# Scan decays in a bidirectional hybrid layer: exponents from bf16 products of split cumulative sums instead of f32 segment sums

## Chip, cores and metric

The kernel runs on the 8 cores of one Trainium2 chip, one launch, no exchange between cores. Each core has one half of the sequence of one batch element; the second half's core works on the reversed sequence. The metric is the device time of the slowest core in microseconds, smaller is better.

## What is computed

One layer: a modulated RMS norm and one input projection, differential attention beside a bidirectional Mamba-2 scan, the output projection, then a gated MLP with a convolution. The change lies in the scan (chunks of 128 positions, 8 heads, both directions):

```
a_cs     = cumsum(a)                                # a = dt * A, for each head, within a chunk
decay_in = exp(a_cs[l] - a_cs[s]) for s <= l, else 0
y_diag   = einsum('bclgn,bcsgn->bgcls', C, B) * decay_in @ (x * dt)
y_off    = C @ H_prev * exp(a_cs)                   # H: state carried from chunk to chunk
y        = y_forward + y_backward + skip; gated by silu(z), group RMS norm
```

For the backward direction the sum and the mask are mirrored (s >= l).

## The kernel before

Stages follow one another: `front` (norm, keys and values of the other half, convolutions, step sizes dt), `ssd` (scan, with the projections k, v, q, z of the own half woven in), `attention`, `oproj`, `ffn`. Between front and ssd stands a barrier; attention starts when the scan's last values are stored. Each engine has its own instruction list in a fixed order written by hand; semaphores tie them together. Waits are in order: what stands behind a waiting instruction of an engine waits too.

`ssd` has 16 chunks. The backward part has 15 steps k = 0 to 14 (chunks 15 to 1). In each, TensorE runs two or three projection entries (`pe_ent`, eight products of 512 columns for a k, v or q block; one for a rotation, "rot") and one state product (`pe_state`, line 1178); VectorE updates Hb (`dve_h`), ScalarE stores it as bf16 (Hbb). The forward part has 16 steps ci = 0 to 15. TensorE in a step: `pe_out(ci)` (lines 1207, 1208, then 1212, 1215), first half of the segment sums of chunk ci+2, the small products C B of chunk ci+2 (`pe_cb`, line 1195), the first q entry, the z product (`pe_z`, line 1045), second segment half, transposes of the finished chunk (`pe_tr`), state product, further q entries. q entries: step 0 a one-column one and a full one; 1 a one-column one; 2, 10, 13 two full ones; 3, 4, 6, 7, 9, 11, 14 one; 5 a rotation and one; 8 one and a rotation; 12 and 15 a rotation.

Segment sums (`pe_seg`): for four heads at a time, PSUM bank 0 gets SL x Yf + SU x Yb, where SL and SU are strict triangles of ones and Yf, Yb (f32, 128 x 8 x 128) are the triangles TU, TL times `a`. `dve_yf` makes Yf on VectorE, `pool_yb` makes Yb on GpSimd. The result holds the exponent of both directions at once: below the diagonal one, above it the other. `act_exp` exponentiates it into Eb (bf16). The bank is single, so a half waits for the exponential of the half before it. `dve_w` (lines 1357 to 1366) multiplies C B by the masks TU and TL (cbm), makes xdt, and multiplies Eb by cbm into Wm, for both directions. ScalarE in a step: entry copies, exponential of the first half, Silu of z (`act_z`), bf16 copy of Hf (`act_hfb`), exponential of the second half, copy of the transposed output (`act_ssm`), squares, logarithm and exponential of the norm (`act_finish`). Exponential and Silu lie in different table sets.

GpSimd also sums the rotated keys (`pool_ent`, krst) and, behind its 15 backward steps, issues the DMA that overwrites wA, the k weights, by the q weights (line 1466). SyncE stores k, q (rings of three buffers, `kst`) and v (ring of four, `vst`) blocks in the order of the entries and reads the rotation tables.

`front` computes the inclusive sums of `a` in each chunk as its first of three products in `pe_ec` and keeps only their exponentials (EC).

## Time and profile before

| | us |
|---|---|
| median of 3 runs | 1792.25 (1791.58 to 1798.35) |
| profiled execution, own time | 1790.94 |
| its span, slowest core (3) | 1789.7 |
| spans of the 8 cores | 1772.7 to 1789.7 |
| granted clock of TensorE, mean by core | 0.963 to 0.970 |
| TensorE busy / VectorE / ScalarE / GpSimd | 91% / 50% / 59% / 9% |
| share of TensorE in the chain that ended last | 79% |

The span counts from the first to the last instruction of the core. Busy shares are over the whole span with its five stages; a stage has its own. Records of matmuls overlap: a record of 0.38 us is followed by the next after 0.216 us. A few records are missing from the trace.

### The profile page before, as it was taken

How to read it: one execution, taken by the hardware profiler on the slowest of the kernel's cores; microseconds unless marked ns; L12 is line 12 of the kernel's file. 1: busy time of each engine (PE TensorE's matmuls, PEld its weight loads, DVE VectorE, ACT ScalarE, POOL GpSimd, SP SyncE). 2: the span in 40 equal slices, each digit the busy share in tenths (PEclk: the TensorE clock that was granted, in tenths of full speed). 3: DMA queues.
4: the chain of work that ended last, by engine and by line, in shares of the span. 5: the costliest groups of instructions: out<-in, count | busy, mean ns of one | idle time of the engine just before them, and what ended most of it. 6: DMA issues, size and time to landing. Idle time of an engine off the chain costs nothing.

```text
span 1789.7 us, 26752 instructions; the slowest of 8 cores (1772.7 to 1789.7 us)
## 1 busy us (share of the span) xinstructions
PE 1621.7 (91%) x9443; PEld 704.4 (39%) x9443; DVE 898.8 (50%) x1404; ACT 1047.7 (59%) x1419; POOL 163.5 (9%) x178
## 2 busy tenths in 40 slices
PE   4799899897777679999999999997899999999998
PEld 1466555443333312222223322244554444444443
DVE  1234467757887814445542232255545554456544
ACT  0345577544654579999998899952344541354511
POOL 0000010011111100000000000000023320022200
PEclk8799999999998989999999999998999999999999
DMA  9945255132000076342311100136369992387722
...
DMA packets 191203, 160.87 MB, mean 90 GB/s; under 512 B 119154, under 2 KB 166898, under 8 KB 190563
## 3 DMA queue, kind: packets, MB, share of 16 engines
...
## 4 chain that ended last, share of the span: by engine, by line
PE 79%; DVE 7%; ACT 4%; issue 4%; DMA 3%; SPq 1%; POOL 0%; DVEq 0%; ACTq 0%; POOLq 0%
PE ps L1701 15%; PE ps L1662 9%; PE ps L2226 9%; PE ps L2207 9%; PE ps L2215 8%; PE ps L158 5%; PE ps L1709 5%; PE ps L453 4%; PE ps L1034 3%; DMA wabh<-w_ada 2%; PE ps L1979 2%; PE ps L431 2%; PE ps L415 1%; PE ps L1027 1%; PE ps L1187 1%
## 5 line engine op out<-in xcount | busy, mean ns | idle before, releaser
L1749 ACT ACTIVATE PT<-ps 128x1024 bf16<-128x1024 f32 x512 | 499.5, 1020 | 37.6 <-PE ps L1662 14.9
L1701 PE MATMUL ps<-PT,vA 128*128 128x512 bf16 x1024 | 313.1, 385 | 1.5
L1662 PE MATMUL ps<-qT,kT 64*128 64x512 bf16 x1024 | 200.6, 389 | 5.8 <-DVE y L1448 4.4
L2207 PE MATMUL ps<-h2T,wgb 128*128 128x512 bf16 (+1 forms) x880 | 163.3, 336 | 1.9 <-DVEq L65 1.1
L2226 PE MATMUL ps<-wfob,actT 128*128 128x512 bf16 x704 | 153.8, 382 | 7.5 <-DVE actT L2277 7.5
L2215 PE MATMUL ps<-h2T,wub 128*128 128x512 bf16 x704 | 159.1, 379 | 0.0
L1662 PEld LDWEIGHTS ps<-qT,kT 64*128 64x128 bf16 x1024 | 49.1, 93 | 173.3 <-issue 173.3
L2247 ACT ACTIVATE facc<-facc 128x1024 f32<-128x1024 f32 x44 | 46.5, 1057 | 116.5 <-DVE facc L2266 116.5
L2207 PEld LDWEIGHTS ps<-h2T,wgb 128*128 128x128 bf16 x880 | 76.1, 97 | 91.2 <-issue 4.1
L2226 PEld LDWEIGHTS ps<-wfob,actT 128*128 128x128 bf16 x704 | 69.1, 98 | 92.1 <-issue 10.5
L1701 PEld LDWEIGHTS ps<-PT,vA 128*128 128x128 bf16 x1024 | 59.7, 97 | 114.9 <-issue 114.9
L1709 PE MATMUL ps<-PT,ones_b 128*32 128x512 bf16 x1024 | 102.4, 390 | 0.0
L2215 PEld LDWEIGHTS ps<-h2T,wub 128*128 128x128 bf16 x704 | 67.0, 98 | 78.1 <-issue 0.4
L2253 ACT ACTIVATE fraw<-ot 128x1024 f32<-128x1024 f32 x16 | 16.9, 1058 | 132.5 <-DVE ot L2288 132.5
L2277 DVE TENSOR_TENSOR actT<-ps,facc 128x512 bf16<-128x512 f32 x88 | 56.7, 686 | 45.6 <-ACT facc L2247 45.6
L2240 ACT ACTIVATE fraw<-ps 128x512 f32<-128x512 f32 (+1 forms) x110 | 53.2, 506 | 41.2 <-PE ps L2207 41.2
L2264 DVE SCALAR_TENSOR_TENSOR facc<-fraw,pc,facc 128x1024 f32<-128x1024 f32 x44 | 56.4, 1281 | 39.3 <-ACT facc L2245 39.3
L1034 PE MATMUL ps<-hTw,wA 128*128 128x512 bf16 x256 | 65.5, 408 | 7.5 <-DVEq L65 7.5
L1709 PEld LDWEIGHTS ps<-PT,ones_b 128*32 128x32 bf16 x1024 | 26.2, 92 | 109.0 <-issue 109.0
L1772 DVE SCALAR_TENSOR_TENSOR adas<-wab,cact,adas 128x256 f32<-128x256 f32 x128 | 61.8, 483 | 11.7
L1830 DVE COPY dsum<-ps 96x512 f32<-96x512 f32 x16 | 11.0, 686 | 112.9 <-PE ps L1645 112.9
L2168 POOL DMA_DIRECT2D wgb<-w_ffn_in x42 | 37.1, 884 | 293.3 <-PE ps L2215 282.7
...
## 6 DMA issues: line engine op xcount, KB each, us to landing
wab<-w_ada SPq DMA_DIRECT2D x18, 1024.0 KB, 9.9
...
```

Source lines behind the costliest of these rows:

```text
L158: ins = pe.matmul(c.pb[n.banks[kc % 4]][:, i * 128:(i + 1) * 128], lhsT=src(4 * gi + i)[:, kc * 128:(kc + 1) * 128], rhs=n.dg[(4 * gi + i) ...
L453: ins = pe.matmul(bank(k)[:, 0:c1 - c0], lhsT=wxb[u % 3][:, kc, :], rhs=src[:, kc, c0:c1], start=kc == 0, stop=kc == 7)
L1034: ins = pe.matmul(b[:, :], lhsT=wA[:, kc, ch * 128:(ch + 1) * 128], rhs=hTw[:, kc, g * 512:(g + 1) * 512], start=kc == 0, stop=kc == 7)
L1662: ins = pe.matmul(pb[2 * (n % 2) + sub][:, :], lhsT=kT[prt, h, kt * 128:(kt + 1) * 128], rhs=qT[prt, h, qg * 512:(qg + 1) * 512], start=Tr ...
L1701: ins = pe.matmul(bank(sub, u)[:, :], lhsT=vA[:, kt, h * 128:(h + 1) * 128], rhs=PT[i % NPT][:, sub * 512:(sub + 1) * 512], start=kt == 0, ...
L1709: ins = pe.matmul(bank(2, u)[32 * k:32 * k + 32, :], lhsT=ones_b[:, 0:32], rhs=src, start=kt == 1, stop=kt == 31)
L1749: act.activation(out=PT[n % NPT][:], in_=ps[:, b:b + 1024], func=AF.Exp, scale=0.125)._wait_ge(sc_ok.s, sc_ok.at(n)).then_inc(pt_ok.s, 1)
L1772: dve.scalar_tensor_tensor(out=cols, in0=wab[i % 2][:, kc, :], scalar=c.cact[:, kc:kc + 1], in1=cols, op0=ALU.mult, op1=ALU.add).then_inc( ...
L2207: ins = pe.matmul(pb[k % 2][:, 0:r1 - r0], lhsT=wgb[wj][:, kc, :], rhs=h2T[:, kc, t0 - 1 + r0:t0 - 1 + r1], start=kc == 0, stop=kc == 7)
L2215: ins = pe.matmul(pb[2 + ug][:, :], lhsT=wub[wj][:, kc, :], rhs=h2T[:, kc, t0 + ug * 512:t0 + (ug + 1) * 512], start=kc == 0, stop=kc == 7)
L2226: ins = pe.matmul(pb[4 + hf + 2 * (t % 2)][:, :], lhsT=actT[:, j, ti * 128:(ti + 1) * 128], rhs=wfob[:, j, hf * 512:(hf + 1) * 512], start ...
L2277: dve.tensor_tensor(out=actT[:, j, ug * 512:(ug + 1) * 512], in0=pb[2 + ug][:, :], in1=acc[aj][:, ug * 512:(ug + 1) * 512], op=ALU.mult)._ ...
```

## The change

For each direction the cumulative sums within a chunk, which front has in PSUM, are copied to `dta1` (f32, 128 positions x 16 chunks x 8 heads). At the start of `ssd`, VectorE splits each into three bf16 parts whose sum is the f32 value (`dve_parts`), TensorE transposes the six tiles, VectorE copies them to SBUF and SyncE writes them to DRAM (`cst_d`). From there SyncE reads for each chunk (`sp_rows`) three rows into R and 24 rows (three parts x 8 heads) into Lt, at partitions 0 and 32 for the two directions. The other rows of R hold -1 for the own head and 0 for the rest (NEGH), the other rows of Lt hold 1 or 0. One bf16 product Lt x R then gives the difference of two cumulative sums, exactly accumulated in f32; a second product, identity x NEG with NEG repeated for four heads, adds -1e30 where the mask cuts. So a chunk has four pieces of 512 columns (`pe_seg(ci, q)`, q = 2 x half + direction), each followed by its own exponential. Eb has both directions apart, the masked products cbm become one copy cbs, and Yf, Yb and `pool_yb`, `dve_yf` go. Pieces of chunks 0 and 1 move to backward steps 8 to 14, and the order of pieces in a forward step is spread over four places. `Lt` takes the place of `dta1` after the split.

The diff, without lists of semaphores:

```diff
--- before.py
+++ after.py
...
+    c.off_dta1 = m.lo
...
+        pe.wait_ge(cs_cp.s, cs_cp.at(1))
...
+            pe.wait_ge(cs_cp.s, cs_cp.at(0))
...
                 dve_xw(s - 8)
+            if s == 10:
+                dve.wait_ge(dt_ok.s, dt_ok.at(1))
+                for h2 in range(2):
+                    dve.tensor_copy(out=c.dta1[:, h2 * 128:(h2 + 1) * 128], in_=pb[2 - h2][:, 0:128])._wait_ge(ec_ok.s, ec_ok.at(h2)).then_inc(cs_cp.s, 1)
             if s >= 12 and s < NU:
...
-    Yf = m.sb("Yf", [128, 8, 128], F32); Yb = m.sb("Yb", [128, 8, 128], F32)
-    Ebs = [m.sb(f"Eb{i}", [128, 8, 128], BF16) for i in range(2)]
-    cbm = m.sb("cbm", [128, 2, 2, 128], BF16)
+    R = [m.sb(f"segR{i}", [128, 8, 128], BF16) for i in range(2)]
+    NEG = m.sb("neg", [128, 2, 128], BF16)
+    Ebs = [m.sb(f"Eb{i}", [128, 2, 8, 128], BF16) for i in range(2)]
+    cbs = m.sb("cbs", [128, 2, 128], BF16)
...
-    y1s = [m.sb(f"y1{i}", [128, 512], F32) for i in range(2)]; y2 = m.sb("y2", [128, 512], F32)
+    y1s = [m.sb(f"y1{i}", [128, 512], F32) for i in range(2)]
+    csT = nc.alloc_sbuf_tensor_at("csTs", [128, 6, 128], BF16, offset=m.lo)
+    y2 = m.sb("y2", [128, 512], F32)
+    csp = nc.alloc_sbuf_tensor_at("csp", [128, 6, 128], BF16, offset=m.lo)
+    Lt = nc.alloc_sbuf_tensor_at("segL", [128, 2, 2, 128], BF16, offset=c.off_dta1)
...
         for k, (buf, sg) in enumerate(((sing, sin_in), (cosg, cos_in))):
...
+    csv = c.cst_d.rearrange("a (n h) t -> a n h t", h=8)
...
+    def sp_rows(n):
+        if n >= 2:
+            sp.wait_ge(seg_mm.s, seg_mm.at(4 * n - 5))
+        for d in range(2):
+            sp.dma_start(out=R[n % 2][32 * d:32 * d + 3, :, :], in_=csv[3 * d:3 * d + 3, n, :, :]).then_inc(r_in[n % 2].s, 16)
+            sp.dma_start(out=Lt[32 * d + 3:32 * d + 27, n % 2, d, :], in_=csv[3 * d:3 * d + 3, n, :, :]).then_inc(r_in[n % 2].s, 16)
...
     def sp_prog():
         for k in range(2):
...
-        for e in range(NE):
-            sp_ent(e)
+        for k in range(15):
+            for e in bsteps[k]:
+                sp_ent(e)
+            if k == 2:
+                sp.wait_ge(cst_ok.s, cst_ok.at(0))
+                sp.dma_start(out=c.cst_d.rearrange("a p t -> p a t"), in_=csT[:]).then_inc(cst_out.s, 16)
+                sp.wait_ge(cst_out.s, cst_out.at(0))
+                sp.wait_ge(seg_z.s, seg_z.at(6))
+                sp_rows(0); sp_rows(1)
+            if k == 12:
+                sp_rows(2)
+            if k == 14:
+                sp_rows(3)
+        for ci in range(16):
+            for e in fsteps[ci]:
+                sp_ent(e)
+            if ci + 4 < 16:
+                sp_rows(ci + 4)
...
     def dve_xw(n, d, ci):
...
-    def pe_seg(ci, hg):
-        k = 2 * ci + hg
+    def pe_cs():
+        pe.wait_ge(csp_ok.s, csp_ok.at(5))
+        for j in range(6):
+            ins = pe.transpose(out=pbf(0)[:, j * 128:(j + 1) * 128], in_=csp[:, j, :], identity=c.identb)
+        ins.then_inc(cst_mm.s, 1)
...
+    def pe_seg(ci, q):
+        k = 4 * ci + q
+        hg, d = divmod(q, 2)
         if k > 0:
...
-        pe.wait_ge(yf_ok.s, yf_ok.at(ci))
-        pe.wait_ge(yb_ok.s, yb_ok.at(ci))
-        pe.matmul(pb[0][:, :], lhsT=c.SL, rhs=Yf[:, hg * 4:(hg + 1) * 4, :], start=True, stop=False)
-        pe.matmul(pb[0][:, :], lhsT=c.SU, rhs=Yb[:, hg * 4:(hg + 1) * 4, :], start=False, stop=True).then_inc(seg_mm.s, 1)
+        else:
+            pe.wait_ge(cst_ok.s, cst_ok.at(0))
+        if q == 0:
+            pe.wait_ge(r_in[ci % 2].s, r_in[ci % 2].at(4 * (ci // 2) + 3))
+        pe.matmul(pb[0][:, :], lhsT=Lt[:, ci % 2, d, :], rhs=R[ci % 2][:, hg * 4:(hg + 1) * 4, :], start=True, stop=False)
+        pe.matmul(pb[0][:, :], lhsT=c.identb, rhs=NEG[:, d, :].unsqueeze(1).to_broadcast([128, 4, 128]), start=False, stop=True).then_inc(seg_mm.s, 1)
...
     def pe_cb(ci):
...
         if ci > 0:
-            pe.wait_ge(cbm_ok.s, cbm_ok.at(2 * ci - 1))
+            pe.wait_ge(cbm_ok.s, cbm_ok.at(ci - 1))
...
+    segs_b = {8: ((), ((0, 0),)), 9: ((), ((0, 1),)), 10: ((), ((0, 2),)), 11: ((), ((0, 3),)), 12: ((), ((1, 0),)), 13: (((1, 1),), ((1, 2),)), 14: ((), ((1, 3),))}
...
     def pe_prog():
         for k, ci in enumerate(range(15, 0, -1)):
+            for cq in segs_b.get(k, ((), ()))[0]:
+                pe_seg(*cq)
             for e in bsteps[k]:
                 pe_ent(e)
+            if k == 1:
+                pe_cs()
             pe_state(k, ci)
-            if k == 10:
-                pe_seg(0, 0); pe_cb(0); pe_seg(0, 1)
-            if k == 13:
-                pe_seg(1, 0)
+            for cq in segs_b.get(k, ((), ()))[1]:
+                pe_seg(*cq)
+            if k == 9:
+                pe_cb(0)
+            if k == 14:
                 pe_cb(1)
-                pe_seg(1, 1)
...
             for e in fsteps[ci][:1]:
                 pe_ent(e)
+            if ci + 2 < 16:
+                pe_seg(ci + 2, 1)
             pe_z(ci + 1)
             if ci + 2 < 16:
-                pe_seg(ci + 2, 1)
+                pe_seg(ci + 2, 2)
             if ci > 0:
                 pe_tr(ci - 1)
+            if ci + 2 < 16:
+                pe_seg(ci + 2, 3)
             if ci + 1 < 16:
...
             for e in fsteps[ci][1:]:
...
-    def act_exp(ci, hg):
-        if hg == 0 and ci > 1:
+    def act_exp(ci, q):
+        hg, d = divmod(q, 2)
+        if q == 0 and ci > 1:
...
-        act.activation(out=Ebs[ci % 2][:, hg * 4:(hg + 1) * 4, :], in_=pb[0][:, :].rearrange("p (h l) -> p h l", l=128), func=AF.Exp)._wait_ge(
-            seg_mm.s, seg_mm.at(2 * ci + hg)).then_inc(eb_ok.s, 1)
+        act.activation(out=Ebs[ci % 2][:, d, hg * 4:(hg + 1) * 4, :], in_=pb[0][:, :].rearrange("p (h l) -> p h l", l=128), func=AF.Exp)._wait_ge(
+            seg_mm.s, seg_mm.at(4 * ci + q)).then_inc(eb_ok.s, 1)
...
     def act_hfb(ci):
...
         for k, ci in enumerate(range(15, 0, -1)):
+            for cq in segs_b.get(k, ((), ()))[0]:
+                act_exp(*cq)
             for e in bsteps[k]:
...
+            for cq in segs_b.get(k, ((), ()))[1]:
+                act_exp(*cq)
             if k == 10:
-                act_exp(0, 0); act_exp(0, 1)
                 act_hfb(0)
-            if k == 13:
-                act_exp(1, 0); act_exp(1, 1)
         act_z(0)
         for ci in range(16):
+            if ci + 2 < 16:
+                act_exp(ci + 2, 0)
             for e in fsteps[ci][:1]:
...
             if ci + 2 < 16:
-                act_exp(ci + 2, 0)
+                act_exp(ci + 2, 1)
             act_z(ci + 1)
...
             if ci + 2 < 16:
-                act_exp(ci + 2, 1)
+                act_exp(ci + 2, 2)
             if ci > 0:
                 act_ssm(ci - 1)
+            if ci + 2 < 16:
+                act_exp(ci + 2, 3)
             act_finish(ci)
             for e in fsteps[ci][1:]:
...
-    def dve_yf(ci):
-        if ci > 0:
-            dve.wait_ge(seg_mm.s, seg_mm.at(2 * ci - 1))
-        dve.tensor_tensor(out=Yf[:], in0=c.TU.unsqueeze(1).to_broadcast([128, 8, 128]), in1=bc3(aaw[:, 0, ci, :], 8, 128), op=ALU.mult).then_inc(yf_ok.s, 1)
+    def dve_parts():
...
+        for k in range(3):
+            for d in range(2):
+                part = csp[:, 3 * d + k, :]; rest = c.dta1[:, d * 128:(d + 1) * 128]
+                if k > 0:
+                    step(dve.tensor_tensor(out=rest, in0=rest, in1=csp[:, 3 * d + k - 1, :], op=ALU.subtract)._wait_ge(csp_ok.s, csp_ok.at(2 * k - 2 + d)))
+                    dve.wait_ge(st.s, c.nd)
+                dve.tensor_copy(out=part, in_=rest).then_inc(csp_ok.s, 1)
...
+    def dve_csT():
+        dve.tensor_copy(out=csT[:].rearrange("p a t -> p (a t)"), in_=pbf(0)[:, 0:768])._wait_ge(cst_mm.s, cst_mm.at(0)).then_inc(cst_ok.s, 1)
...
     def dve_w(ci):
...
-        dve.wait_ge(cb_mm.s, cb_mm.at(ci))
-        for d, mask in enumerate((c.TU, c.TL)):
-            dve.tensor_tensor(out=cbm[:, :, d, :], in0=pb[2][:, 0:256].rearrange("p (g l) -> p g l", l=128), in1=mask.unsqueeze(1).to_broadcast([128, 2, 128]),
-                              op=ALU.mult).then_inc(cbm_ok.s, 1)
+        dve.tensor_copy(out=cbs[:].rearrange("p g l -> p (g l)"), in_=pb[2][:, 0:256])._wait_ge(cb_mm.s, cb_mm.at(ci)).then_inc(cbm_ok.s, 1)
         if ci >= 2:
...
-        dve.wait_ge(cbm_ok.s, cbm_ok.at(2 * ci + 1))
+        dve.wait_ge(cbm_ok.s, cbm_ok.at(ci))
...
-            dve.wait_ge(eb_ok.s, eb_ok.at(2 * ci + g))
-            dve.tensor_tensor(out=Wm[:, :, g * 4:(g + 1) * 4, :], in0=Ebs[ci % 2][:, g * 4:(g + 1) * 4, :].unsqueeze(1).to_broadcast([128, 2, 4, 128]),
-                              in1=cbm[:, g, :, :].unsqueeze(2).to_broadcast([128, 2, 4, 128]), op=ALU.mult).then_inc(wm.s, 1)
+            dve.wait_ge(eb_ok.s, eb_ok.at(4 * ci + 2 * g + 1))
+            dve.tensor_tensor(out=Wm[:, :, g * 4:(g + 1) * 4, :], in0=Ebs[ci % 2][:, :, g * 4:(g + 1) * 4, :],
+                              in1=cbs[:, g, :].unsqueeze(1).unsqueeze(1).to_broadcast([128, 2, 4, 128]), op=ALU.mult).then_inc(wm.s, 1)
...
     def dve_y(ci):
...
         dve_xw(0, 1, 15)
+        dve_parts()
+        for d, mat in enumerate((c.SL, c.SU)):
+            dve.tensor_scalar(out=NEG[:, d, :], in0=mat, scalar1=-1e30, scalar2=None, op0=ALU.mult).then_inc(seg_z.s, 1)
...
             for e in bsteps[k]:
                 dve_ent(e)
+            if k == 1:
+                dve_csT()
             dve_h(k, 1, ci, Hb)
-            if k == 8:
-                dve_yf(0)
-            if k == 11:
-                dve_yf(1)
             if k == 12:
...
         for ci in range(16):
             dve_h(15 + ci, 0, ci, Hf)
-            if ci + 2 < 16:
-                dve_yf(ci + 2)
             if ci + 1 < 16:
...
-    def pool_yb(ci):
-        if ci > 0:
-            pool.wait_ge(seg_mm.s, seg_mm.at(2 * ci - 1))
-        pool.tensor_tensor(out=Yb[:], in0=c.TL.unsqueeze(1).to_broadcast([128, 8, 128]), in1=bc3(aaw[:, 1, ci, :], 8, 128), op=ALU.mult).then_inc(yb_ok.s, 1)
...
     def pool_prog():
...
-        pool_yb(0)
+        for i in range(2):
+            pool.tensor_copy(out=R[i][:], in_=bc3(pc[:, NEGH:NEGH + 8], 8, 128)).then_inc(seg_z.s, 1)
+        pool.wait_ge(csp_ok.s, csp_ok.at(5))
+        pool.memset(Lt[:], 0.0).then_inc(seg_z.s, 1)
+        pool.wait_ge(seg_z.s, seg_z.at(4))
+        for d in range(2):
+            pool.memset(Lt[32 * d:32 * d + 3, :, d, :], 1.0).then_inc(seg_z.s, 1)
+        pool.wait_ge(seg_z.s, seg_z.at(6))
         for k in range(15):
             for e in bsteps[k]:
                 pool_ent(e)
-            if k == 11:
-                pool_yb(1)
...
         for ci in range(16):
-            if ci + 2 < 16:
-                pool_yb(ci + 2)
             for e in fsteps[ci]:
...
+    c.cst_d = nc.dram_tensor("csT", [6, 128, 128], BF16).ap()
...
+        for base in (0, 32):
+            for r in range(24):
+                pcol[base + 3 + r, NEGH + r % 8] = -1.0
...
```

## Rows read from the trace of the kernel before

**Rows 1.** Timeline of TensorE, line 1212, one pair a chunk: start us, length us, engine, line.
```profile
...
431.01 0.38 PE L1212 MATMUL ps<-Hfb,CT 128*128 128x256 bf16 x2
...
495.86 0.38 PE L1212 MATMUL ps<-Hfb,CT 128*128 128x256 bf16 x2
...
508.33 0.38 PE L1212 MATMUL ps<-Hfb,CT 128*128 128x256 bf16 x2
...
612.99 0.38 PE L1212 MATMUL ps<-Hfb,CT 128*128 128x256 bf16 x2
...
```

**Rows 2.** Windows: from:to, length, busy us (instructions) by engine, granted clock, DMA share, GB/s.
```profile
...
431.00:613.00 182.00, 132.12 (x800) 64.58 (x796) 154.12 (x224) 97.12 (x188) 27.82 (x15) 0.92 0.08 20
...
443.00:445.00 2.00, 0.00 (x0) 0.03 (x1) 2.00 (x3) 0.86 (x4) 0.00 (x0) 0.92 0.00 0
445.00:447.00 2.00, 2.00 (x3) 0.97 (x4) 2.00 (x4) 0.00 (x0) 0.00 (x0) 0.50 0.00 0
...
```

**Rows 3.** Timeline of one forward step, all engines.
```profile
...
450.15 1.89 PE L1045 MATMUL ps<-wz,hTw 128*128 128x512 bf16 x8
...
450.85 0.59 ACT L1281 ACTIVATE Eb<-ps 128x512 bf16<-128x512 f32 x1
...
451.46 1.28 ACT L1078 ACT_TABLE_LOAD   x1
...
452.75 0.60 ACT L1078 ACTIVATE sz<-ps 128x512 f32<-128x512 f32 x1
...
453.88 1.28 ACT L1281 ACT_TABLE_LOAD   x1
...
453.91 1.89 POOL L1454 TENSOR_TENSOR Yb<-cm,aaw 128x1024 f32<-128x1024 f32 x1 [13.03 <-PE ps L1188]
...
453.97 2.38 DVE L1167 TENSOR_TENSOR Hf<-Hf,EC 128x512 f32<-128x512 f32 x1 [1.51 <-ACT Hfb L1290]
...
455.18 0.60 ACT L1281 ACTIVATE Eb<-ps 128x512 bf16<-128x512 f32 x1
...
456.51 0.38 PE L1178 MATMUL ps<-xw,B_tok 128*128 128x256 bf16 x2 [2.53 <-ACT ssmT L1309]
...
```

**Rows 4.** Groups of instructions from 431 to 613 us, as in the page's part 5.
```profile
...
L1187 PE MATMUL ps<-Yf,cm 128*128 128x512 f32 x52 | 29.5, 651 | 18.8 <-DVE Yf L1349 15.5 <-POOL Yb L1454 3.3
L1188 PE MATMUL ps<-Yb,cm 128*128 128x512 f32 x52 | 29.4, 651 | 0.0
...
L1167 DVE TENSOR_TENSOR Hf<-Hf,EC 128x512 f32<-128x512 f32 x14 | 19.8, 1411 | 7.9 <-ACT Hfb L1290 7.9
...
L1349 DVE TENSOR_TENSOR Yf<-cm,aaw 128x1024 f32<-128x1024 f32 x13 | 16.1, 1240 | 0.0
...
L1357 DVE TENSOR_TENSOR cbm<-ps,cm 128x256 bf16<-128x256 f32 x28 | 10.5, 416 | 0.0
...
```

**Rows 5.** Timeline of VectorE, last product of two chunks that follow each other.
```profile
...
441.53 0.69 DVE L1385 TENSOR_TENSOR y<-y,sz 128x512 f32<-128x512 f32 x1
...
451.77 0.69 DVE L1385 TENSOR_TENSOR y<-y,sz 128x512 f32<-128x512 f32 x1
...
```

**Rows 6.** Timeline of the backward part and the turn to the forward steps.
```profile
...
338.22 2.19 DVE L1401 TENSOR_TENSOR dw<-dtw,EC 128x128 f32<-128x128 f32 x2 [0.21 <-DVEq L65]
...
390.75 1.10 PE L1187 MATMUL ps<-Yf,cm 128*128 128x512 f32 x2 [0.92 <-ACT Eb L1281]
...
408.45 0.94 POOL L1466 DMA_DIRECT2D wA<-w_in  x1
...
409.68 1.21 PE L1187 MATMUL ps<-Yf,cm 128*128 128x512 f32 x2 [3.41 <-ACT Eb L1281]
...
423.09 0.94 PE L1031 MATMUL ps<-hTw,wA 128*128 128x1 bf16 x32
...
```

**Rows 7.** DMA issues from 330 to 650 us: KB each, median us to landing.
```profile
...
vs<-svst SPq DMA_DIRECT2D x16, 128.0 KB, 5.4
...
wA<-w_in POOLq DMA_DIRECT2D x1, 1024.0 KB, 14.0
...
```

13 lines of the change are left out of this document (7 added, 6 removed).

## Prediction

> **What bounds the kernel now.** I started from the shares of waits and of the chain that ended last. Of the 1789.7 us span the scan stage takes the stretch from about 338 to 640 us; nothing of the change lies behind it, and attention starts when the stage's last stores are made, so what the stage gains or loses goes through to the end whole. I then cut the stage at the first "out" products of the chunks (line 1212, one pair for each chunk). From chunk 1 to chunk 14, the 13 forward steps 1 to 13, it takes 612.99 - 431.01 = 182.0 us [rows 1], 14.0 us a step. In that stretch TensorE and VectorE are both busy for most but not all of the time [rows 2], so neither is simply full; I read the timeline of one step to see which chain closes.
>
> That chain is [rows 3]: the z product starts on TensorE at 450.15; ScalarE must first finish the exponential of the previous half (450.85), load the Silu table (451.46, 1.28 us), apply Silu (452.75), copy Hf, load the exponential's table again (453.88) and take the second exponential (455.18), then copy the transposed output; only then may TensorE start the next state product (456.51), which is 6.36 us after the z product started. Then come any remaining projections and the next step. The other part of a step is TensorE's own: the out products 1.3, a segment pair, two small products, one projection of eight products (1.73 us by their spacing), the z product. Twice in each step the segment sums take 1.72 us: four passes of 0.43 us issued one after another for 512 f32 columns (their records, 0.59 us each, overlap) [rows 4]. They also wait for Yf: 15.5 us over the 13 steps, and once 3.3 us for Yb [rows 4]. A step with one full projection and little disturbance takes 508.33 - 495.86 = 12.47 us [rows 1]. VectorE needs, undisturbed, 451.77 - 441.53 = 10.24 us a step [rows 5]; but where it runs beside GpSimd's Yb a 0.68 us product becomes 2.38 us (453.97 against Yb at 453.91 [rows 3]), and its mean over the 14 is 1.41 us [rows 4].
>
> **The sum, forward steps.** Removed from TensorE: four f32 segment halves, 2 x 1.72 = 3.44 us a step. Added: four pieces of two bf16 products of 512 columns. The rate of such products is 0.216 us each (eight take 1.73), so 0.43 us a piece, 1.73 us a step. No row shows a product whose moving operand repeats one block four times (the mask NEG) or whose stationary tile is mostly zeros; bounds are 0.216 us and the old 0.86 us a product. It is nearest in kind to the bf16 projections, and I take 0.216. What was one chained exponential is now four: exp 0 and exp 1 before the z product, exp 2 and exp 3 behind it, all through one PSUM bank. Each piece waits for the exponential of the one before it.
>
> A new step with one full projection, from the start of out: out 1.3, piece 0 0.45, small product 0.12, projection 1.73, piece 1 0.45, so z starts at 4.05. On ScalarE the projection's copy ends 0.27 us behind z's start, exp 1 at 0.87 (before, the Silu table load started 1.31 behind z's start [rows 3]). From there by the same rows: load to Silu 1.29, Silu and Hf copy 1.13, load 1.30, exp 2 0.60: 5.19. Piece 3 then takes 0.1 + 0.43, and the state product starts at 5.8 instead of 6.36. ScalarE takes exp 3 and the squares beside the next out. Step: 4.05 + 5.8 + 0.22 = 10.07 us, against 12.47. What hid is told by the same chain: piece 2 and the transposes lie inside ScalarE's chain, at nothing; were that cover gone, 0.43 us a step.
>
> The order of table sets stays (exponential, Silu, exponential), so two loads a step, none added. ScalarE then does about 8.5 us a step: two loads 2.6, four exponentials 2.2, Silu, Hf and the transposed copy 1.6, squares and root 1.6, a projection 0.5. VectorE loses Yf (1.24, of which 1.14 is pitch) and one of two cbm products (0.42 [rows 4]); the remaining one is a copy of the same 256 f32 columns, taken at the same 0.33 pitch: 10.24 - 1.14 - 0.33 = 8.8 us, 9.4 with a rope product. Wm is the same 1024 bf16 elements. Both stay below 10.07, which is why the TensorE-ScalarE chain is the one I count with, and the waits on Yf and Yb end.
>
> Steps 1 to 13 hold: six single ones (60.4); three with two projections, 11.8 each (35.4); step 5 (rotation and one) 10.8; step 8 10.4; step 12 (rotation alone) 9.2; step 1 (one column) 9.3, VectorE's. Sum 135.6 us. Before, the same count with 12.47, 14.2, 12.7, 12.8, 11.0, 11.3 gives 165.2, and 182.0 was seen: 16.8 us are disturbances, from Yb against VectorE and from the clock.
>
> **The clock.** The granted clock is 0.92 over the stretch [rows 2], so about 16% of it ran at 1.2 GHz: after TensorE had idled from 443 to 445 us, waiting for Yf, the next 2 us show 0.50, and a segment half took 3.3 us rather than 1.72. The Trainium skill, "TensorE: Matmul & The Clock Gate", section "HAM oscillation", says that waits between bursts of products make the gate fall again, again and again in a loop; this is a rule against the change, since it takes busy work out and leaves a wait in each step. If the gate fell in each step, the result would be the slower rival below. The trace agrees with the fall behind a long wait; but it holds 2.4 GHz through many waits of 2.53 us behind the transposes, and this is the only such wait that the new step keeps (from 6.6 to 9.2 us behind out). Worked out from rows: a step wholly at 1.2 GHz would be out 2.2, piece 0.9, small 0.2, projection 3.46, piece 0.9, z 3.46, then Silu to exp 2 3.1, piece 0.9, state 0.4: 15.5 us, which is 5.1 above the mean 10.43 of the clean steps. With the share of before, 0.16, this costs 0.16 x 5.1 x 13 = 10.6 us. I keep that and drop Yb's part. Forward: 135.6 + 10.6 = 146.2, so 35.8 us less. Bounds of what is kept: 0 (46.4 less) and 16.8 (29.6 less).
>
> **Backward part and the turn.** In step 10 two segment halves and their stall of 0.92 us [rows 6] go; 4 pieces and the six transposes of the parts come (1.8 + 0.35): 4.5 becomes 2.2, 2.4 us less. At the start VectorE gets ten small operations for the three parts of each sum and two for NEG (0.2 us each by the spacing of Dm, with waits 2.5 + 0.4), and GpSimd two 1024-element copies instead of one Yb: a pair of small products took 2.19 us there beside Yb [rows 6]. So the first state update is about 3.5 us later. It had 3.3 us of cover (the second state product), and what is left shows as a rotation about 1 us late, bounds 0 and 3.
>
> Stages 13 and 14 lose the 3.41 us stall on Eb and two f32 halves [rows 6]. But this gain is not kept: the query weights are read into wA by a GpSimd DMA issued at 408.45, when the last rotation is done, and landed 14.0 us later [rows 7]; the first query product starts at 423.09, 14.6 us behind the issue [rows 6]. In the new order TensorE would be there about 7 us behind the issue. The stall moves to wA. Landing is 11.8 to 14 us behind issue over the cores; I take 13. The issue comes 2.4 earlier, 1 later and 0.35 earlier (cbm), the landing 1.5 nearer: first query product 3.3 us earlier. Bounds 2 and 5. Step 0 is then longer by 1.5 us: before, its state product (428.4) waited for no exponential; now it stands behind piece 3, so behind exp 2. Turn in all: 1.8 us less.
>
> **SyncE's queue.** At step 2 it waits for the sums, writes them, waits for the landing and reads eight row tiles. A 128 KB store lands after 5.4 us [rows 7], and a DMA issue takes 0.6, so the queue stands some 10 us; behind it wait the v and k stores. They use rings of four and three buffers, and a k buffer is next written one group of nine entries later, 13 us or more. Cost nothing; without that cover up to 10 us. Forward, four small reads a step, 2.4 us of SyncE's time, are issued two steps ahead.
>
> **Front.** Two copies of 128 columns on VectorE, at most 0.5 us: taken whole.
>
> Sum: 1790.94 (the profiled execution's own time, 1.2 beside its span) - 35.8 - 1.8 + 0.5 = 1753.8. That execution is 1.3 below the median of the runs, so 1754 to 1755; I say 1754.
>
> **Rivals.**
> A. Forecast: 1742 to 1766 us, from the bounds kept (29.6 to 46.4 forward, and about 3 either way for the turn). Chance 0.60.
> B. The clock is worse, not ruinous. Granted 0.8: share 0.4, 10.43 + 2.0 = 12.5 us a step, 19.7 us less: about 1770, the case reaching from 1766 to 1785. For it: the stall before the query weights and the lighter steps. Against: the long waits on Yf go. 0.16.
> C. The slower side: the clock stays at 1.2 GHz through the forward steps. 15.5 + about 0.3 for the doubles against 14.0 makes 13 x 1.8 = 23 more, about 1812; it decides from a granted clock of about 0.65 downward, where 3.6 of the 5.1 us are lost. 0.05.
> D. The change doesn't do what it says: products with the repeated operand run at the old rate. Pieces 0, 1 and 3 then take 1.3 more each, 13.9 us a step, as before: 1788 to 1793. 0.04.
> E. SyncE's stand reaches the stores, so the k copies: up to 10 us more, 1760 to 1765. 0.05.
> F. The chain is shorter than counted and VectorE's 8.8 to 9.4 bounds: 13 more steps at 0.9 less, with a full clock: about 1735 to 1742. 0.10.
>
> The range leaves out most of B, and C and D: 1738 to 1770. Half a per cent, 9 us, is about what a measurement of this kernel can tell from no change: faster 0.90, same 0.05, slower 0.05.
>
> **What would show it.** Line 1212's pitch near 10.1 us in single steps; a wait of 2.5 to 3 us of the third or fourth segment piece on Eb in each step; two table loads a step; seg products at 0.216 us pitch; no wait of TensorE on Yf; VectorE's Hf product back at 0.69; the first query product waiting 5 or 6 us for wA; SyncE standing near 357 with no engine waiting. Wrong it would be by a granted clock under 0.85 from 431 us on, by table loads beyond two a step, or by VectorE late with Wm or the normalised rows.

## The result and the profile after

The changed kernel takes 0.9862 of the time before, 95% interval 0.9838 to 0.9885: 24.7 us less (20.6 to 29.0), on 1791. The forecast was 37 us less. Its median of 5 executions, 1773.48 us, holds disturbed ones, which the ratio leaves out. The profiled execution took 1767.59 us, and the span of its slowest core is 1766.5. That is 23.35 us below the 1790.94 of the profiled execution of before, where the prediction's sum said 37.1. The miss is 13.8 us.

All eight cores, then stretches of core 1, the slowest. The columns of the windows are those of [rows 2].

```profile
span 1766.5 us, 26800 instructions; the slowest of 8 cores (1746.3 to 1766.5 us)
...
PE 1595.0 (90%) x9449; PEld 696.4 (39%) x9449; DVE 862.8 (49%) x1387; ACT 1065.1 (60%) x1451; POOL 135.3 (8%) x167
```

```profile
420.00:431.00 11.00, 7.07 (x50) 3.16 (x51) 4.57 (x8) 6.11 (x11) 0.00 (x0) 0.66 0.07 21
431.00:596.00 165.00, 117.93 (x847) 61.55 (x846) 123.97 (x203) 115.69 (x219) 4.13 (x3) 0.88 0.10 24
```

GpSimd is nearly empty now (27.8 us before), ScalarE has more work in a shorter stretch, and the granted clock (1.0 is 2.4 GHz, 0.5 is 1.2 GHz) of the forward steps is 0.88 where it was 0.92. The same view one forward step at a time (steps 0, 2, 8 and 10) shows that the clock and the lengths of the steps are very uneven:

```profile
412.50:433.32 20.82, 10.53 (x94) 5.23 (x91) 10.35 (x17) 10.25 (x20) 0.00 (x0) 0.75 0.38 84
...
443.02:463.60 20.58, 12.35 (x73) 5.61 (x71) 10.91 (x18) 9.52 (x20) 0.00 (x0) 0.70 0.11 8
...
519.70:530.03 10.33, 7.54 (x67) 3.95 (x64) 7.93 (x15) 8.50 (x17) 0.00 (x0) 1.00 0.06 15
...
541.50:556.00 14.50, 11.71 (x73) 5.70 (x71) 7.03 (x12) 9.79 (x21) 0.00 (x0) 0.79 0.05 13
```

The out products that marked the steps of before [rows 1] are line 1259 now. Shown are the first ones of chunks 0, 1, 2, 3 and 14.

```profile
412.50 0.38 PE L1259 MATMUL ps<-Hfb,CT 128*128 128x256 bf16 x2
...
433.32 0.38 PE L1259 MATMUL ps<-Hfb,CT 128*128 128x256 bf16 x2
...
443.00 0.61 PE L1259 MATMUL ps<-Hfb,CT 128*128 128x256 bf16 x2
...
463.57 0.38 PE L1259 MATMUL ps<-Hfb,CT 128*128 128x256 bf16 x2
...
589.89 0.38 PE L1259 MATMUL ps<-Hfb,CT 128*128 128x256 bf16 x2
```

From chunk 1 to 14 it is 156.6 us, against 182.0 before and 146.2 forecast. Step 0 alone is 20.8 us (11.5 before), step 2 is 20.6 (16.9 before); steps 3 to 13 together are 126.3 (153.8 before). So the changed kernel is shorter everywhere but in steps 0 and 2. The groups of the forward part, as in [rows 4]:

```profile
...
L1234 PE MATMUL ps<-segR,segL 128*128 128x512 bf16 x52 | 21.6, 415 | 40.4 <-ACT Eb L1339 35.0 <-DMA segL<-csT 5.4
...
L1091 ACT ACT_TABLE_LOAD x14 | 18.0, 1283 | 0.3
...
L1339 ACT ACT_TABLE_LOAD x13 | 16.7, 1283 | 0.2
...
L1205 DVE TENSOR_TENSOR Hf<-Hf,EC 128x512 f32<-128x512 f32 x13 | 8.9, 685 | 8.4 <-ACT Hfb L1348 8.4
```

Two table loads a step, Hf's product at 0.69 us instead of 1.41, and the segment products wait for Eb alone, 35.0 us in all, but for one wait of 5.4 us for a row read. At full clock a step with one projection is, almost to the tenth, the 10.07 us that the prediction worked out. Step 3 of core 6 is 10.11:

```profile
461.60:471.71 10.11, 7.32 (x64) 3.83 (x62) 5.98 (x12) 7.44 (x12) 0.00 (x0) 1.00 0.07 18
```

On core 1 step 8 is the undisturbed one. It has a rotation beside its projection. TensorE and ScalarE in it, in order of time:

```profile
522.84 1.89 PE L1058 MATMUL ps<-wz,hTw 128*128 128x512 bf16 x8
...
523.10 0.59 ACT L1339 ACTIVATE Eb<-ps 128x512 bf16<-128x512 f32 x1
...
523.71 1.28 ACT L1091 ACT_TABLE_LOAD   x1
...
526.14 1.28 ACT L1339 ACT_TABLE_LOAD   x1
...
527.43 0.60 ACT L1339 ACTIVATE Eb<-ps 128x512 bf16<-128x512 f32 x1
...
528.17 0.38 PE L1234 MATMUL ps<-segR,segL 128*128 128x512 bf16 x1 [2.79 <-ACT Eb L1339]
...
528.77 0.38 PE L1216 MATMUL ps<-xw,B_tok 128*128 128x256 bf16 x2
```

The Silu table load starts 0.87 us behind the z product (forecast 0.87), the state product 5.93 behind it (forecast 5.8), and the step is 10.33 us long (forecast 10.4 with its rotation).

### The profile page after: what moved, and what is told of

Its sections match the earlier page's. It is cut to its first block, busy times and chain, and to the rows that moved or that the text cites. A ratio compares the mean times of both kernels' runs of the same rounds, so it can differ in the third digit from the quotient of the medians.

```text
span 1766.5 us, 26800 instructions; the slowest of 8 cores (1746.3 to 1766.5 us)
## 1 busy us (share of the span) xinstructions
PE 1595.0 (90%) x9449; PEld 696.4 (39%) x9449; DVE 862.8 (49%) x1387; ACT 1065.1 (60%) x1451; POOL 135.3 (8%) x167
## 4 chain that ended last, share of the span: by engine, by line
PE 80%; ACT 6%; DVE 5%; DMA 5%; issue 3%; SPq 1%; DVEq 0%; POOL 0%; ACTq 0%; POOLq 0%
PE ps L1766 16%; PE ps L1727 9%; PE ps L2272 9%; PE ps L2291 9%; PE ps L2280 8%; PE ps L158 5%; PE ps L1774 5%; PE ps L454 4%; PE ps L1047 3%; DMA wabh<-w_ada 2%; PE ps L2044 2%; PE ps L432 2%; PE ps L416 1%; PE ps L1040 1%; ACT L1339 1%
## 5 line engine op out<-in xcount | busy, mean ns | idle before, releaser
L2312 ACT ACTIVATE facc<-facc 128x1024 f32<-128x1024 f32 x44 | 46.5, 1057 | 116.5 <-DVE facc L2331 116.5
L2291 PEld LDWEIGHTS ps<-wfob,actT 128*128 128x128 bf16 x704 | 69.5, 99 | 93.2 <-issue 12.4
L2318 ACT ACTIVATE fraw<-ot 128x1024 f32<-128x1024 f32 x16 | 16.9, 1058 | 133.9 <-DVE ot L2353 133.9
L1234 PE MATMUL ps<-segR,segL 128*128 128x512 bf16 x64 | 26.5, 414 | 45.5 <-ACT Eb L1339 40.1
```

The lines of the kernel that those rows point to most:

```text
L2291: ins = pe.matmul(pb[4 + hf + 2 * (t % 2)][:, :], lhsT=actT[:, j, ti * 128:(ti + 1) * 128], rhs=wfob[:, j, hf * 512:(hf + 1) * 512], start ...
```

## Experiments

The ratio is always to the kernel before; 0.001 is 1.8 us. By the intervals, the difference of two ratios is known to some 4 or 5 us only. The lengths are between first out products, in us. Four columns are of core 1 in each profile (of before, core 3 is 11.5, 11.3, 16.9 and 153.8); the last gives steps 3 to 13 from the shortest to the longest of the eight cores, since the time is that of the slowest core and core 1 is not always like it.

| run | ratio (95%) | step 0 | step 1 | step 2 | steps 3 to 13 | the same, all cores |
|---|---|---|---|---|---|---|
| before | 1 | 11.5 | 11.3 | 16.8 | 152.9 | 149.9 to 158.1 |
| b1_no_yb | 0.9957 (0.9943 to 0.9972) | 11.5 | 9.3 | 14.5 | 147.5 | 146.3 to 147.5 |
| b2_no_yf_yb | 0.9886 (0.9868 to 0.9904) | 12.0 | 9.2 | 14.5 | 138.0 | 136.2 to 138.3 |
| b3_bf16 | 0.9845 (0.9823 to 0.9866) | 13.9 | 7.9 | 11.9 | 131.6 | 131.6 to 133.5 |
| changed kernel | 0.9862 (0.9838 to 0.9885) | 20.8 | 9.7 | 20.6 | 126.3 | 124.2 to 127.6 |
| a1_wa_early | 0.9823 (0.9807 to 0.9839) | 11.6 | 9.4 | 16.7 | 127.3 | 125.9 to 129.6 |
| a2_qh_late | 0.9873 (0.9853 to 0.9893) | 18.9 | 9.6 | 14.2 | 129.5 | 125.9 to 136.6 |
| d1_qh_one | 0.9851 (0.9834 to 0.9869) | 22.4 | 9.2 | 14.8 | 129.7 | 126.0 to 129.7 |
| d2_qh_one_wa | 0.9800 (0.9783 to 0.9818) | 13.1 | 9.5 | 14.4 | 129.6 | 129.6 to 129.8 |
| c1_exp2_first | 0.9823 (0.9806 to 0.9840) | 14.5 | 11.2 | 14.8 | 116.6 | 116.6 to 127.1 |
| c2_all | 0.9728 (0.9713 to 0.9742) | 8.6 | 12.1 | 11.6 | 116.5 | 116.4 to 123.6 |
| c3_all_tr_first | 0.9729 (0.9709 to 0.9748) | 8.6 | 12.2 | 11.6 | 116.6 | 116.5 to 119.7 |

**Where the gain comes from.** These two start from the kernel before and take one cost away at a time. They leave the product out from chunk 2 on, which then uses the factor of chunk 1, so that its decays are wrong in value; the work that is left is the same.

```diff
@@ b1: GpSimd, forward
         for ci in range(16):
-            if ci + 2 < 16:
-                pool_yb(ci + 2)
@@ b2: VectorE too
-            if ci + 2 < 16:
-                dve_yf(ci + 2)
```

> The kernel before, with GpSimd's Yb made only for chunks 0 and 1 (chunks 2 to 15 use the one of chunk 1, so their backward decays are left wrong in value); everything else runs. My count held Yb's meeting with VectorE at 6 to 9 us of the 182 us of the 13 forward steps. Theory 1: 6 to 12 us less than before, 1780 to 1786, Hf product back at 0.69 us. Rival (Yb's collisions are covered): under 3 us.

> As b1_no_yb, and Yf too is made only for chunks 0 and 1. The segment products stay f32 and their exponentials one chain. It shows what the waits on Yf and VectorE's 1.14 us a step are worth without cheaper products. Theory 1 (chain of TensorE and ScalarE sets the step): another 0.86 us a step, 11 us, 1768 to 1776, so within a few us of the kernel after, and the cheap bf16 products then give only what the four exponentials take back. Rival (the products themselves are what counts): b2 stays above 1780.

Without Yb 7.7 us go, without both 20.4, each inside what was expected. In the first, VectorE's Hf product on core 1 is already back at 0.69 us (1.46 before in the same window, from 431 to 575 us), and the wait for Yf is 7.9 us (12.5 before, core 3); in the second no segment product waits for a factor. The rows are of core 1 of the kernel without Yb:

```profile
L1187 PE MATMUL ps<-Yf,cm 128*128 128x512 f32 x44 | 26.5, 688 | 8.2 <-DVE Yf L1349 7.9 <-issue 0.2
...
L1167 DVE TENSOR_TENSOR Hf<-Hf,EC 128x512 f32<-128x512 f32 x11 | 7.6, 688 | 2.0 <-ACT Hfb L1290 2.0
```

The third prices the cheap products, on top of that, and has the same wrong decays:

```diff
@@ b3: as b2, and
-    Yf = m.sb("Yf", [128, 8, 128], F32); Yb = m.sb("Yb", [128, 8, 128], F32)
+    Yf = m.sb("Yf", [128, 8, 128], BF16); Yb = m.sb("Yb", [128, 8, 128], BF16)
+    SLb = m.sb("SLb", [128, 2, 128], BF16)            # SL and SU, copied once
-        pe.matmul(pb[0][:, :], lhsT=c.SL, rhs=Yf[:, hg * 4:(hg + 1) * 4, :], start=True, stop=False)
+        pe.matmul(pb[0][:, :], lhsT=SLb[:, 0, :], rhs=Yf[:, hg * 4:(hg + 1) * 4, :], start=True, stop=False)
```

> The kernel before without its two decay products on VectorE and GpSimd beyond chunk 1, as in the earlier run (later chunks keep the decays of the first two), and with these two factors and their triangular partners held as bf16, so that the four products of a step run at the bf16 rate, with the order of the work and the number of exponentials as before. It prices the cheap products alone. Theory (TensorE was on the path after the vector products had gone): single steps fall from 11.4 to 12.8 us to 9.5 to 10.5 us and the time to 1740 to 1752 us against 1768 of the run with f32 products. Rival (the products were hidden behind ScalarE and VectorE, or the granted clock takes back what they free): within 5 us of that run, 1763 to 1772 us.

0.9845 against 0.9886: 7 us, about a third of what the theory said. The time lies in the range of the rival (1763 to 1772), though the gain is just above the 5 us it allowed. The record of a product falls from 0.73 to 0.45 us, but TensorE now waits longer for the transposed copy of ScalarE, and the clock falls. TensorE's longest waits on core 1 from 431 to 575 us, f32 first, bf16 second, and the window of the second:

```profile
PE ps L1178 <- ACT ssmT L1309: 26.4, 11, 2.5
```

```profile
PE ps L1178 <- ACT ssmT L1310: 41.2, 12, 3.9
```

```profile
431.00:575.00 144.00, 97.56 (x696) 51.09 (x694) 115.90 (x192) 88.94 (x172) 4.14 (x3) 0.87 0.13 24
```

(The last figures of a wait are its number of times and the longest.) The granted clock was 0.92 in this window with f32 products. So, taken in this order, some 20 us come from the two vector products that are gone, and only some 7 from TensorE's relief. The two together are a little more than the 25 of the change, by less than the noise. Two more exponentials a step, in the order in which the change has them, did not make steps 3 to 13 longer than b3's: 126.3 against 131.6 us.

**Step 0: the load of wA.** GpSimd issues it once the last key projection has run. Here that is ahead of its last rotation and not behind it.

```diff
         for k in range(15):
+            if k == 13:
+                pool.wait_ge(p_mm.s, p_mm.at(use[last_k]))
+                pool.dma_start(out=wA[:], in_=c.wv[:, :, 0:512]).then_inc(wA_in.s, 16)
             for e in bsteps[k]:
                 pool_ent(e)
-        pool.wait_ge(p_mm.s, p_mm.at(use[last_k]))
-        pool.dma_start(out=wA[:], in_=c.wv[:, :, 0:512]).then_inc(wA_in.s, 16)
```

> The kernel after, but GpSimd issues the read of the query weights into wA ahead of the last backward rotation (it waits for the last k projection alone), not behind it. Theory 1 (the miss at the turn is the landing of wA, 7.5 us of wait and then some 3 us of products at 1.2 GHz): the issue comes 5 to 7 us earlier, the wait falls from 5 to 8 us on the cores to under 2, and the time falls by 6 to 9 us against the kernel after, to 1758 to 1762. Rival (the chip is slowed by something else at the turn, v stores or SyncE, and wA only ends last): the landing moves little, under 2 us gained, 1766 to 1768.

It gave 7 us against the changed kernel, as the first theory said. Step 0 is 11.6 us on core 1 and up to 13.3 on others (18.8 to 22.5 in the changed kernel). Where the load stands in the changed kernel and in this one on core 1 (instruction: duration in ns, start; then landing):

```profile
L1533 POOL DMA_DIRECT2D wA<-w_in x1: 919/919/919, 406.9 to 406.9; - x1
...
DMA to landing us min/median/max: 14.1/14.1/14.1
```

```profile
L1532 POOL DMA_DIRECT2D wA<-w_in x1: 919/919/919, 389.4 to 389.4; - x1
...
DMA to landing us min/median/max: 9.2/9.2/9.2
```

It is issued at 389.4 us, 7.7 us earlier in the stage (the key sums show that this core runs 9.8 us ahead in this profile), lands after 9.2, and no wait of TensorE for wA is left on any core; on core 1 it was 7.5 us.

**Step 2: the stores of the halo query.** These are four transfers of 128 elements, one bf16 in each partition, issued by SyncE beside the row reads of the next chunks. First I only moved them, behind the row reads of step 11.

```diff
         if kind == "qr":
-            sp.wait_ge(qh_ok.s, qh_ok.at(1))
-            for i in range(4):
-                sp.dma_start(out=c.qh_d.rearrange(...)[:, i, :, :], in_=qhst[:, i:i + 1]).then_inc(qhout.s, 16)
+            return
...
             if ci + 4 < 16:
                 sp_rows(ci + 4)
+            if ci == 11:
+                sp.wait_ge(qh_ok.s, qh_ok.at(1))
+                for i in range(4):
+                    ...
```

> The kernel after, but the four stores of the halo query column (512 elements of 2 bytes) leave SyncE behind the row reads of step 11 instead of in step 1. Theory 1 (the 18 to 22 us of forward step 2 come from these stores, 15 us each in landing, which hold up the row reads or ScalarE's instructions on the same DMA engines): step 2 takes 12 to 13.5 us, no wait on segL, about 6 us less in all, 1761. Rival (step 2 is long because of its two projections and the clock): step 2 stays above 16 us and the time within 2 us of the kernel after.

Step 2, which was 17.6 to 23.1 us over the cores, fell to 11.7 to 14.8, but the ratio stayed where it was, 2 us the wrong way, inside both intervals. But others came: core 4, the slowest, now has a step 13 of 21.8 us (11.9 in the changed kernel), with two waits that the profile calls "remote", and still the wait of step 0 for wA, 7.8 us:

```profile
ACT Eb L1341 <- remote: 8.0, 1, 8.0
...
DVE y L1446 <- remote: 4.2, 1, 4.2
```

Core 2 has waits of 2.5 and 2.2 us of the kind at 563 and 566 us. The stores are issued at 557.8 to 559.7 on core 4, and by the trace's DMA records their pieces were through at 561.1, while the two waits of core 4 end at 575.2 and 575.9. So the stores trouble other work wherever they stand, by more than their own stream of pieces. The next kernel keeps the place and makes them one transfer of 128 pieces of 8 bytes. Its attention stage then reads the halo query back in eight small transfers instead of four, which the cut below leaves out:

```diff
-            for i in range(4):
-                sp.dma_start(out=c.qh_d.rearrange("(s i r) o -> s i r o", s=8, i=4, r=16)[:, i, :, :], in_=qhst[:, i:i + 1])
+            sp.dma_start(out=c.qh_d.rearrange("(p i) o -> p (i o)", i=4), in_=qhst[:])
```

> The changed kernel with the halo query stored by one transfer of 128 pieces of 8 bytes in place of four of 128 pieces of 2 bytes, issued at the same place; the reader in the attention stage takes it in eight small transfers in place of four. Theory (the many 2-byte pieces hold up the row reads and other transfers): step 2 falls from 18 to 23 us to 12 to 14 us with nothing growing at steps 13 and 14, the store lands in under 8 us, and the time is 5 to 8 us below the changed kernel's, ratio to the kernel before about 0.982. Rival (it is the place in SyncE's queue, the wait for the halo query, that holds the rows back): step 2 stays at 18 us or more and the time within 2 us of the changed kernel's.

The issue of the four stores in the changed kernel and of the one here, and its landing, on core 1:

```profile
L1138 SPq DMA_DIRECT2D qhs<-qhst x4: 597/605/633, 436.8 to 438.8; - x4
```

```profile
L1137 SPq DMA_DIRECT2D qhs<-qhst x1: 406/406/406, 433.9 to 433.9; - x1
```

```profile
qhs<-qhst SPq DMA_DIRECT2D x1, 1.0 KB, 3.5
```

The profile has no landing time for the four. The 15 us in the expectation of a2_qh_late are those of the four loads that read the halo query back in the attention stage, line 1666, issued at 632 us:

```profile
qTh<-qhs SPq DMA_DIRECT2D x4, 0.2 KB, 15.8
```

The DMA records of the trace show the pieces themselves: the 512 of two bytes run from 438.1 to 446.5 us in the changed kernel, beside row pieces of 2048 bytes that take up to 4.2 us each, and from 438.3 to 440.5 in the kernel before, where no rows are read. The 128 pieces of eight bytes run from 434.7 to 435.0 us, and row pieces take 0.1 to 0.3 us. The one store lands after 3.5 us. Step 2 is 14.1 to 14.9 us on all eight cores, no core waits for a row read, and of "remote" waits only two are left, of 1.5 and 1.8 us. The time, though, fell by only 2 us where 5 to 8 were expected, within the two intervals. On the mean of the cores step 2 fell by 5.3 us (19.8 to 14.5). But steps 3 to 13 became 3.4 us longer on core 1 (step 13 from 11.9 to 14.7) and 2 us longer on core 5, and these two are the slowest; and step 0 kept its wait. With both repairs:

> The same single store, and the load of wA issued ahead of the last rotation as in the run with the early wA. Theory: the two gains are of different steps (2, and 0 with 1) and add up: 12 to 15 us below the changed kernel's, ratio about 0.978, about 1750 us. Rival (steps gained at the start are lost later to a lower granted clock or to another late transfer): no more than 8 us below it.

0.9800, 11 us below the changed kernel: short of the 12 to 15 that were expected, and 9 below the single store alone. No wait for wA, for a row or for more than 0.3 us for a value store is left, and of "remote" waits only two, of 1.2 and 1.7 us. VectorE's wait for the value stores (3.7 to 6.5 us in step 0 of d1) went with the early load; that the two had been in each other's way on the DMA engines is my reading.

**The order of the pieces.** Piece 2 is multiplied in the middle of the z product, so that its exponential runs ahead of Silu's table load, and piece 3 ahead of the transposes.

```diff
-            pe_z(ci + 1)
-            if ci + 2 < 16:
-                pe_seg(ci + 2, 2)
+            pe_z(ci + 1, (lambda: pe_seg(ci + 2, 2)) if ci + 2 < 16 else None)   # after product 4 of 8
+            if ci + 2 < 16:
+                pe_seg(ci + 2, 3)
             if ci > 0:
                 pe_tr(ci - 1)
-            if ci + 2 < 16:
-                pe_seg(ci + 2, 3)
...
                 act_exp(ci + 2, 1)
+                act_exp(ci + 2, 2)
             act_z(ci + 1)
             act_hfb(ci + 1)
-            if ci + 2 < 16:
-                act_exp(ci + 2, 2)
```

> The changed kernel with piece 2 of a chunk's exponents multiplied in the middle of the z product, piece 3 ahead of the transposes, and the exponential of piece 2 ahead of Silu's table load on ScalarE. Theory of the chain (TensorE's wait of 2.8 us a step for piece 2's exponential to clear the bank is what keeps a single step at 10.3 to 10.9 us): single steps fall to 9.0 to 9.6 us and the time by 8 to 14 us against the changed kernel's. Rival (ScalarE and VectorE, with 8 to 9 us of work a step and their own hand-overs, stand just behind): the wait goes but steps fall by under 0.4 us and the time by under 4 us.

On core 1 the steps with one projection became 9.6 to 10.0 us (3, 4, 6, 7), 10.7 (9) and 12.4 (11), where 9.0 to 9.6 were expected, and steps 3 to 13 are 116.6 instead of 126.3. But the whole gained 7 us, just short of the theory's 8. Steps 0 and 2 kept their stalls (on core 0 step 2 is 19.9 us), and core 1 is the fastest of this profile: on the slowest two, cores 5 and 6, steps 3 to 13 still take 127.1 and 122.3. TensorE's wait of 2.79 us for the exponential went, and one of 2.2 for the transposed copy came. What tells the cores apart, and what I hadn't counted, is the clock. The same window of this kernel on core 1 and on core 5:

```profile
431.00:570.00 139.00, 101.39 (x783) 50.10 (x781) 115.07 (x183) 107.64 (x205) 5.31 (x4) 0.98 0.10 28
```

```profile
431.00:570.00 139.00, 105.00 (x718) 51.27 (x719) 106.89 (x172) 98.99 (x191) 4.13 (x3) 0.88 0.10 26
```

0.98 against 0.88; the changed kernel has 0.87 to 0.89 in this window on all cores, this one 0.87 to 0.98. What the order is worth without the stalls is told by d2 and the next, c2, which differ by this order alone, and by 13 us.

> The early load of wA, the single store of the halo query, and the order of the pieces of the run that put the second exponential first. If the gains of separate places add up: ratio 0.98 minus 0.004, about 0.976. If the shorter steps only bring the clock down: 0.98. In the run that put the second exponential first TensorE's new wait is 2.2 us a step for ScalarE's transposed copy, ahead of the state product; here it stands as there, at 25 to 30 us in all.

0.9728, better than either case of the expectation: with the two stalls gone, the order gives 13 us rather than 7. The granted clock from 431 to 570 us is 0.98 or 0.99 on five cores and 0.92 to 0.95 on the other three (0.88 to 0.90 in d2). The slowest core, 5, is one of the three: its steps 3 to 13 take 123.5 us where core 1 has 116.5. This is the fastest kernel of the study, 49 us below the kernel before and 24 below the changed one.

> As the run with all three, but with the transposes ahead of the fourth piece again, so that ScalarE's transposed copy is asked for one product earlier. Theory (the wait moved from the second piece's exponential to that copy, and the copy is late because its transposes are): the 2.2 us a step wait for the copy falls to about 1 us, single steps go from 9.6 to 10.6 to 9 to 9.8 us, and the ratio is about 0.97. Rival (ScalarE is at its own bound: 9.0 us of work in a step of 9.6): nothing changes, ratio within 0.001 of the other's.

Its only difference to c2 is that the transposes stand ahead of piece 3. The rival held: the same time and the same steps. TensorE's wait for the copy in c2 (core 5) and here (core 3), from 431 to 570 us:

```profile
PE ps L1217 <- ACT ssmT L1366: 27.3, 13, 2.2
```

```profile
PE ps L1217 <- ACT ssmT L1366: 27.8, 13, 2.3
```

The copy is late because of what ScalarE does ahead of it without a pause, the third exponential, Silu's table load, Silu and the copy of Hf, and not because of the transposes.

## Why the forecast was right in its sign and 13.8 us off in its size

**The chain of a step held.** The step at full clock was 10.11 us against 10.07 (step 8 10.33 against 10.4), its chain agrees link by link, two table loads, bf16 products at the bf16 rate (0.21 to 0.22 us from one to the next), no wait for Yf or Yb, and the value and key stores unharmed by SyncE's stand (the write of the sums at 358.85, the first row read at 364.57). Rivals D and F did not come: products are not at the old rate, and VectorE is not the bound, though TensorE waits for it in two steps (below). At 1767.6 us the result lies just past the 1766 of A, at the near end of B, with a granted clock of 0.88 between the 0.92 that A kept and B's 0.8. A is even a little narrower than it says: its bounds, added up, give 1740 to 1763. The miss is 3.6 us at the turn and 10.4 in the forward steps, taken from core 3 of before and core 1 of the changed kernel. On the means of the eight cores it is 2.2 at the turn, 9.4 in the forward steps and 1.4 behind chunk 14, so the parts are good to a us or two.

**The turn, "the stall moves to wA": right, but the sum stopped at its end.** wA was issued at 406.88, 1.6 us earlier than before (forecast 1.75, less the 0.5 of the front), and landed after 14.1, not 13; the first query product started at 421.16, so 0.9 later than the 420.3 of the forecast. The wait was 7.5 us, not 5 or 6. The larger part lies behind it. Chunk 1's out product follows it by 12.2 us, 7.9 before; I had added 1.5. After the wait the clock is low (0.66 from 420 to 431 us), and the z product takes 2.88 us instead of 1.89:

```profile
421.16 0.99 PE L1044 MATMUL ps<-hTw,wA 128*128 128x1 bf16 x32 [7.51 <-DMA wA<-w_in]
...
422.82 2.88 PE L1058 MATMUL ps<-wz,hTw 128*128 128x512 bf16 x8
```

A stall was costed by its wait and not by the slow products that follow it; a1_wa_early took both away, 7 us. The z product is 1.0 of the 2.8 us; how the rest divides no run shows.

**Step 2: "four small reads a step are issued two steps ahead", costed at nothing.** This is the step of the prediction that failed. It counted SyncE's issue time and not the small stores that stand in SyncE's queue just ahead of these reads. Forecast 11.8 us and 0.8 for the clock; it took 20.6, so 8.0 of the forward part's 10.4. On core 1 TensorE waits 5.4 us for the rows, and the products behind that wait are slow:

```profile
449.49 0.59 PE L1234 MATMUL ps<-segR,segL 128*128 128x512 bf16 x1 [5.44 <-DMA segL<-csT]
```

Before, the same four stores stood alone, their 512 pieces were through in 2.2 us, and no engine of any core shows a DMA or "remote" wait from 400 to 600 us; step 2 had been long already (16.9), and I had put that on Yb and the clock. That the stores are the cause of the stall is shown by the runs that move them (the wait for the rows goes) and that merge them (it goes too). How they hold the rows up, in SyncE's queue, on the DMA engines or in memory, no run separates. Nor are they all of the 8.0: with one store step 2 of core 1 is still 14.8 us, 2.2 above the forecast, at a granted clock of 0.78. And undoing this alone gave 2 us in the total: other steps of the slowest cores grew. With wA's load it is 11.

**The clock, "share 0.16, 5.1 us for a slow step": two errors that cancelled.** The share was too low. The mean granted clock of steps 3 to 13 was about 0.91, so 0.19 of the time was at 1.2 GHz. The price was too high. The share is one of time, and a slow step of 15.5 us holds 5.1 us of loss, so each us at the low clock costs 0.33 us; a step's 0.16 is then not 0.8 but some 0.5 us. Step 4 bears the price out: 11.84 us at 0.79 on core 1 and 10.11 at 1.00 on core 6, a loss of 1.7 for 5.0 us at the low clock. So estimated, the clock cost steps 3 to 13 0.19 x 126.3 x 0.33 = 7.9 us, and the forecast had 9.0 for them. That this term came out so near is luck. What is longer lies elsewhere: steps 3 to 13 took 126.3 us, 2.8 more than the forecast's 123.5, and in steps 9 and 11 TensorE waits for VectorE's copy of C B, for which the sum had nothing, 2.6 us together on core 1 and 2.3 to 2.6 on all cores:

```profile
531.98 0.27 PE L1242 MATMUL ps<-CT,BT 128*128 128x128 bf16 x2 [0.91 <-DVE cbs L1426]
...
558.66 0.27 PE L1242 MATMUL ps<-CT,BT 128*128 128x128 bf16 x2 [1.66 <-DVE cbs L1426]
```

In step 11 the copy stands behind a rotation product and the two of Hf on VectorE, and the step is 11.9 us long at a full clock. The clean 114.5, 7.9 and 2.6 make 125.0 of the 126.3 us.

The reason given for keeping the old share was wrong too: that the only wait left, like those of 2.53 us of before, would not bring the clock down. It was 2.79 us. In step 10 the clock fell twice behind it, at 541 us, 1.4 behind the end of one such wait, and with the end of the next. One-microsecond windows of the changed kernel around the second:

```profile
550.00:551.00 1.00, 0.00 (x0) 0.00 (x0) 0.00 (x0) 0.99 (x2) 0.00 (x0) 1.00 0.00 0
551.00:552.00 1.00, 0.66 (x2) 0.23 (x3) 0.00 (x0) 0.68 (x2) 0.00 (x0) 0.56 0.00 0
552.00:553.00 1.00, 1.00 (x4) 0.45 (x4) 0.00 (x0) 0.61 (x2) 0.00 (x0) 0.50 0.00 0
```

The products behind the wait start 0.43 us apart instead of 0.22, and the eight of the projection take 2.86 us instead of 1.89.

```profile
551.34 0.58 PE L1234 MATMUL ps<-segR,segL 128*128 128x512 bf16 x1 [2.79 <-ACT Eb L1339]
...
552.58 2.86 PE L1047 MATMUL ps<-hTw,wA 128*128 128x512 bf16 x8
```

In other steps, such as step 8, the same wait left the clock at 1.00. The trace of before already held such a fall behind a wait of 2.53 us, and I had looked at the others only. The product takes 0.58 us there instead of 0.38:

```profile
519.78 0.58 PE L1178 MATMUL ps<-xw,B_tok 128*128 128x256 bf16 x2 [2.53 <-ACT ssmT L1309]
```

```profile
520.00:521.00 1.00, 1.00 (x18) 0.92 (x17) 1.00 (x2) 0.51 (x2) 0.00 (x0) 0.50 0.00 0
```

With the waits of 2.2 and 2.3 us in c2 and c3 the falls are rarer, but they are not gone. Core 5 of c2, step 7:

```profile
485.56 0.41 PE L1217 MATMUL ps<-xw,B_tok 128*128 128x256 bf16 x2 [2.21 <-ACT ssmT L1366]
```

```profile
486.00:487.00 1.00, 1.00 (x22) 1.00 (x22) 0.93 (x2) 0.99 (x2) 0.00 (x0) 0.50 0.03 6
```

So the length of the wait alone does not tell whether the clock falls. The Trainium skill, "TensorE: Matmul & The Clock Gate", section "HAM oscillation", describes the gate falling behind each idle gap between bursts of products, again and again. The trace bears it out here in part, in some of the steps: a mean of 0.88 from 431 to 596 us, far from rival C.

Sum of the miss: 3.6 at the turn, 8.0 in step 2, 2.8 in steps 3 to 13, less 0.4 in step 1 (9.7 us against 9.3 and 0.8): 14.0, beside 13.8 measured; the rest is rounding and what lies behind chunk 14. The kernel with the two stalls taken out, d2_qh_one_wa, comes to 0.9800, or 36 us less, where the prediction had said 37. That is in part luck: it no longer has the wait for wA that the forecast kept, and its steps 3 to 13 are 6 us longer than forecast.
